# Moving the residual's scaling and a sum of squares of the first MLP from VectorE to GpSimd

**Trace summary.** How to read it: one execution, slowest core, us unless ns; L and a number is a source line. 1 busy time by engine, 2 the same in 40 slices (tenths; PEclk the granted TensorE clock), 3 DMA queues, 4 the chain that set the end, 5 groups by cost and what they waited for, 6 DMA issues and landing times.

```text
span 953.0 us, 15487 instructions; the slowest of 8 cores (952.0 to 953.0 us)
## 1 busy us (share of the span) xinstructions
PE 940.1 (99%) x6001; PEld 890.9 (93%) x6001; DVE 710.3 (75%) x1229; ACT 505.5 (53%) x919; POOL 16.0 (2%) x33
## 2 busy tenths in 40 slices
PE   9999999999999999999999999999999999999997
PEld 7799999999999999999999999999988899978885
DVE  5875676766789887797769866989843366689896
ACT  5612333444467633674357534775434455589985
POOL 0100000010000000000000000000000010000000
PEclk9999999999999999999999999999999999999999
DMA  8621111243212222223222321222274164299994
GB/s 253 189 67 45 45 61 52 67 128 116 67 45 90 89 89 67 70 88 110 68 67 96 105 87 48 89 89 89 67 224 141 45 174 172 70 312 312 341 321 166
DMA packets 32520, 114.77 MB, mean 120 GB/s; under 512 B 3920, under 2 KB 5072, under 8 KB 32320
## 3 DMA queue, kind: packets, MB, share of 16 engines
q1 hardware_dynamic: 29808, 103.30, 33.5%
q0 software_dynamic: 2496, 10.47, 3.7%
q10 hardware_dynamic: 144, 0.02, 0.0%
HBM read 113.25 MB, written 0.52 MB: 119 GB/s over the span
## 4 chain that ended last, share of the span: by engine, by line
PE 88%; DVE 6%; ACT 2%; issue 2%; DMA 1%; SPq 1%; DVEq 0%; ACTq 0%
PE PS L758 20%; PE PS L583 19%; PE PS L596 18%; PE PS L790 18%; PE PS L939 5%; PE PS L588 2%; DMA M<-x_in 1%; DVE W_lo L1866 1%; DVE X L1980 1%; DVE R L1604 1%; PE PS L1009 1%; PE PS L996 1%; PE PS L638 1%; DVE raw L1855 1%; PE PS L981 1%
## 5 line engine op out<-in xcount | busy, mean ns | idle before, releaser
L790 PE MATMUL PS<-A_hi,W_hi 128*128 128x320 f32 x384 | 118.8, 309 | 0.4 <-DVE X L1980 0.4
L790 PE MATMUL PS<-A_hi,W_lo 128*128 128x320 f32 x384 | 118.7, 309 | 0.0
L790 PE MATMUL PS<-A_lo,W_hi 128*128 128x320 f32 x384 | 118.4, 308 | 0.0
L1866 DVE TENSOR_TENSOR W_lo<-raw,W_hi 128x512 fp32r<-128x512 f32 (+1 forms) x160 | 84.8, 554 | 16.0 <-ACT W_hi L1133 9.5
L1150 ACT CAST W_hi<-raw 128x1024 fp32r<-128x1024 f32 x51 | 53.3, 1047 | 60.3 <-PE PS L583 29.8
L1588 DVE TENSOR_TENSOR W_lo<-raw,W_hi 128x1024 fp32r<-128x1024 f32 x51 | 62.2, 1221 | 27.5 <-ACT W_hi L1150 26.8
L1980 DVE TENSOR_TENSOR X<-X,PS 128x320 f32<-128x320 f32 x128 | 60.4, 484 | 27.3 <-PE PS L790 26.2
L758 PE MATMUL PS<-G_lo,W_hi 128*128 128x320 f32 x256 | 79.0, 309 | 0.0
L758 PE MATMUL PS<-G_hi,W_hi 128*128 128x320 f32 x256 | 79.0, 309 | 0.0
L758 PE MATMUL PS<-G_hi,W_lo 128*128 128x320 f32 x256 | 78.9, 308 | 0.0
L1118 ACT ACTIVATE W_hi<-raw 128x512 fp32r<-128x512 f32 x96 | 60.1, 633 | 27.1 <-PE PS L790 24.8
(11 more groups left out here) (334 smaller groups left out, 2477.4 us busy)
## 6 DMA issues: line engine op xcount, KB each, us to landing
raw<-weights SPq DMA_DIRECT2D x129, 512.0 KB, 3.7
X<-weights SPq DMA_DIRECT2D x24, 512.0 KB, 11.6
in_g<-weights SPq DMA_DIRECT2D x16, 512.0 KB, 11.3
spare<-weights SPq DMA_DIRECT2D x9, 512.0 KB, 12.2
M<-weights SPq DMA_DIRECT2D x9, 512.0 KB, 11.7
M<-bias_in POOLq DMA_DIRECT2D x13, 320.0 KB, 10.3
X<-x_in SPq DMA_DIRECT2D x8, 320.0 KB, 9.3
X<-x_in POOLq DMA_DIRECT2D x8, 320.0 KB, 9.2
```

The source lines that it names most:

```text
L790: last = pe.matmul(down_ps(i, bank), down_w(fb, i, name, w)[:, P * m:P * (m + 1)], b, start=start and m == 0 and p == 0, stop=(m == len(ti ...
L1866: last = dve.tensor_tensor(lo, of(name), hi, ALU.subtract)
```

**Timings so far.**

| what | value |
|---|---|
| median of 3 runs | 954.25 us |
| the profiled execution, its time and its span | 954.89 us, 953.0 us |
| TensorE (PE) busy | 940.1 us, 99% |
| VectorE (DVE) busy | 710.3 us, 75% |
| ScalarE (ACT) busy | 505.5 us, 53% |
| GpSimd (POOL) busy | 16.0 us, 2% |
| granted TensorE clock of the cores | 0.998 to 0.999 |

**Computes.**

```python
D_MODEL, SEQ, DEPTH, D_FF = 1024, 1024, 2, 4096

def rms_norm(x, g):
    return x * lax.rsqrt(jnp.mean(x * x, axis=-1, keepdims=True) + 1e-6) * g

def squared_relu_mlp(h, w1, w2):
    return jnp.square(jax.nn.relu(h @ w1)) @ w2

def reference(x, ...):
    for layer in range(DEPTH):
        h = rms_norm(x, mix_norm[layer])
        x = x + (retention_pool_mixer(h, ...) if layer % 2 == 0 else chunk_attention(h, ...))
        x = x + squared_relu_mlp(rms_norm(x, ffn_norm[layer]), w_ffn_in[layer], w_ffn_out[layer])
    return rms_norm(x, final_norm)
```

**Change tried.** GpSimd multiplies X by the inverse square of the norm's factor, quarter by quarter, and VectorE's additions of the first block wait for the quarter they need. ScalarE makes the two rows that are multiplied by after the product M6 instead of M7 of the last pair on the way up. In the last block GpSimd adds up the squares of the next norm. VectorE's order in the way down is changed: splits of weights, `next_tile` of the odd tile and `next_low` move to other places between the additions. Three semaphores are replaced by one that counts in threes.

```diff
+SCALED_AT = {0: 1, 1: 2, 2: 3, 7: 4}
...
+            def scale_quarters(i):
+
+                for k, half in ((2 * i, 0), (2 * i + 1, 1), (2 * i, 1), (2 * i + 1, 0)):
+                    quarter = X[:, k, HW * half:HW * (half + 1)]
+                    pool.tensor_tensor(quarter, quarter, scale_rows[half], ALU.mult).then_inc(x_scaled, 1)
+
+            pool.wait_ge(scale_kept, 2)
+            for i in range(PAIRS_FB):
+                scale_quarters(i)
+
+            for k in range(KT):
+                pool.wait_ge(sq_ready, 2 * KT + k + 1)
+                if k == 0:
+                    pool.tensor_copy(SS2, c1[0]).then_inc(ss_added, 1)
+                else:
+                    pool.wait_ge(ss_added, 2 * KT + k)
+                    pool.tensor_tensor(SS2, SS2, c1[k % 2], ALU.add).then_inc(ss_added, 1)
...
-                    if fb == 0 and i == AT[3, "M7"]:
+                    if fb == 0 and i == AT[3, "M6"]:
...
-                        if fb == FB - 1 and n == 1 and i:
+                        if fb == FB - 1 and n == 3 and i:
                             next_tile(2 * i - 1)
...
+                if fb == 0 and n in SCALED_AT:
+                    dve.wait_ge(x_scaled, 4 * i + SCALED_AT[n])
...
-                add_squares(2, k, WIN)
-
-            def scale_pair(i):
-
-                dve.wait_ge(scale_kept, 2)
-                for k in (2 * i, 2 * i + 1):
-                    for half in (0, 1):
-                        last = dve.tensor_tensor(quarter(k, half), quarter(k, half), scale_rows[half], ALU.mult)
-                link(last)
...
-                    if fb == 0 and (j, name) == (3, "M3"):
-                        scale_pair(0)
                 for i in range(PAIRS_FB):
                     a, b = 2 * i, 2 * i + 1
                     x = down_item(fb, i + 1, 0)
-                    final = fb == FB - 1
+                    final, more = fb == FB - 1, x < ITEMS * FB
                     down_add(fb, i, 0, a, 0, 0, ALU.subtract, "M1")
-                    if i:
-                        split_item(x - 1)
-                        if x < ITEMS * FB:
-                            first_sum(x)
+                    if more and i:
+                        first_sum(x)
                     down_add(fb, i, 1, b, 1, 2, ALU.subtract, "M5")
...
                     if final and i:
-                        next_low(2 * i - 2)
+                        next_tile(2 * i - 1)
+                    if i:
+                        split_item(x - 1)
                     down_add(fb, i, 2, a, 1, 0, ALU.subtract, "M6")
                     if i == 0:
                         tile_lo(fb, KT - 1)
-                        down_add(fb, i, 4, b, 1, 0, ALU.add, "M7")
                         split_item(x - 2)
                         split_item(x - 1)
+                        down_add(fb, i, 4, b, 1, 0, ALU.add, "M7")
+                    if more:
+                        split_item(x)
+                    if i == 0:
                         down_add(fb, i, 3, a, 0, 1, ALU.add, "S11")
-                    if x < ITEMS * FB:
-                        split_item(x)
-                    if x < ITEMS * FB and i:
+                    if final and i:
+                        next_low(2 * i - 2)
+                    if more:
                         split_item(x + 1)
...
-                    if fb == 0 and i + 1 < PAIRS_FB:
-                        scale_pair(i + 1)
                     down_add(fb, i, 7, b, 0, 0, ALU.add, "S21")
-                    if final:
+                    if not more:
                         next_tile(b)
-                    if x >= ITEMS * FB:
                         split(U_K1 + 1)
```

More of the change, by code:

```diff
@@ L460, in trunk @@
         up_hi, up_ready, up_done, up_sum = sem("up_hi"), sem("up_ready"), sem("up_done"), sem("up_sum")
-        down_read, scale_kept = sem("down_read"), sem("scale_kept")
+        down_read, scale_kept, x_scaled = sem("down_read"), sem("scale_kept"), sem("x_scaled")
         h_even, h_diff_hi, h_sum_ready = sem("h_even"), sem("h_diff_hi"), sem("h_sum_ready")
@@ L466, in trunk @@
         diff_scaled, b22_scaled, b2_hi, b2_ready = sem("diff_scaled"), sem("b22_scaled"), sem("b2_hi"), sem("b2_ready")
-        t_made, t_hi, t2_ready, t3_ready, t4_ready = (
-            sem("t_made"), sem("t_hi"), sem("t2_ready"), sem("t3_ready"), sem("t4_ready"))
+        t_made, t_hi, t_ready = sem("t_made"), sem("t_hi"), sem("t_ready")
         n_turned, n_hi, n_ready = sem("n_turned"), sem("n_hi"), sem("n_ready")
@@ L754, in product @@
                     if ready is not None and fb == 0 and j == 0:
-                        pe.wait_ge(ready, m + 1)
+                        pe.wait_ge(*ready(m))
                     hi, lo = of(m)
@@ L848, in _ @@
                             pe.wait_ge(c21_made, pair - 1)
-                        product(fb, j, name, 0, True, lambda m: left(2 * m), first_ready)
+                        product(fb, j, name, 0, True, lambda m: left(2 * m), lambda m: (first_ready, m + 1))
                     if name == "M5":
@@ L852, in _ @@
                             pe.wait_ge(c12_made, pair - 1)
-                        product(fb, j, name, 2, True, lambda m: right(2 * m), first_ready)
+                        product(fb, j, name, 2, True, lambda m: right(2 * m), lambda m: (first_ready, m + 1))
                     if name == "M2":
@@ L856, in _ @@
                             pe.wait_ge(q_read, pair - 1)
-                        product(fb, j, name, 1, True, lambda m: left(2 * m + 1), b2_ready)
+                        product(fb, j, name, 1, True, lambda m: left(2 * m + 1), lambda m: (b2_ready, m + 1))
                     if name == "M6":
                         pe.wait_ge(q_kept, pair + 1)
-                        product(fb, j, name, 0, False, lambda m: summed(0, m), t2_ready)
+                        product(fb, j, name, 0, False, lambda m: summed(0, m), lambda m: (t_ready, 3 * m + 1))
                     if name == "M3":
@@ L865, in _ @@
                         pe.wait_ge(u_kept, pair + 1)
-                        product(fb, j, name, 0, False, lambda m: summed(1, m), t3_ready)
+                        product(fb, j, name, 0, False, lambda m: summed(1, m), lambda m: (t_ready, 3 * m + 2))
                     if name == "M4":
                         pe.wait_ge(c22_made, pair + 1)
-                        product(fb, j, name, 0, False, lambda m: summed(2, m), t4_ready)
+                        product(fb, j, name, 0, False, lambda m: summed(2, m), lambda m: (t_ready, 3 * m + 3))
                     if fb == 0 and (j, name) == (0, "M7"):
@@ L1597, in add_squares @@
             def add_squares(v, k, width):
-                of, total = (SQ, SQ1, c1)[v][k % 2][:, 0:width], (SS2 if v == 2 else R)[:, 0:width]
+                of, total = (SQ, SQ1)[v][k % 2][:, 0:width], R[:, 0:width]
                 dve.wait_ge(sq_ready, KT * v + k + 1)
@@ L1907, in sum_inputs @@
                                          op1=ALU.subtract).then_inc(t_made, 1)
-                for i, ready in enumerate((t2_ready, t3_ready, t4_ready)):
+                for i in range(3):
                     if i == 1:
@@ L1914, in sum_inputs @@
                     dve.tensor_tensor(T_lo[:, i, m, :], t_sum[i], T_hi[:, i, m, :].bitcast(F32),
-                                      ALU.subtract).then_inc(ready, 1)
+                                      ALU.subtract).then_inc(t_ready, 1)
             for k in range(KT):
@@ L2084, in _ @@
                         down_add(fb, i, 4, b, 1, 0, ALU.add, "M7")
-                    else:
-                        split_item(x + 1)
                     if final and i:
                         next_low(2 * i - 1)
-                    if x < ITEMS * FB:
+                    if more:
                         split_item(x + 2)
```

**Predicted.** The prediction took TensorE to bound the kernel: removing waits of 2.1 + 1.3 = 3.4 us would give 950.9 us. With about a third to a half lost to GpSimd's reading, it forecast 952.3 us, range 950.2 to 957.5 us.

**Effect.** Change in run time: +0.58%.

The changed kernel took 959.67 us, the median of five runs (959.38 to 961.25); the kernel before took 954.38 us beside it. The ratio is 1.0058, with a 95% interval of 1.0045 to 1.007: within 2%, and clearly slower. The profiled execution has a span of 957.9 us; that of before had 953.0 us.

The account below looks back on a forecast made before the run.

Parts of the forecast that it names:

- TensorE bounds the kernel and stands still only behind VectorE's additions: First MLP: TensorE busy nearly the whole span, waiting for residual additions 2.1 us in the first block, 1.3 us in the last.
- The ceiling of 3.4 us: First and last block: at most 2.1 + 1.3 = 3.4 us of TensorE's waits can come off, giving 950.9 us.
- GpSimd could be several times slower than VectorE and still keep pace: Residual scaling: GpSimd may take 3.6 us per quarter, eight times VectorE's 0.43 us; VectorE not expected to wait for it.
- the weight and the size of the loss: Held-up VectorE instructions: net loss given one chance in four, ending at 957.5 us; partial loss of the gain likelier than none.
- the mechanism: While GpSimd reads its operands, VectorE's instructions with two operands in SBUF are held up, in stretches where VectorE is full.
- a third to a half of the 3.4 us: Share of the gain taken as lost to GpSimd's reading, making 952.3 us the likeliest time.
- the bad case: Full VectorE stretches: the removed 1.71 + 1.62 us comes back about twice, ending at 957.5 us; one chance in four.
- the reordering gains nothing where TensorE never waits: VectorE's changed order: no gain wherever TensorE has no wait.
- the 1.3 us of waits: Last block of the first MLP: TensorE's waits for VectorE's residual additions, 1.3 us, counted as removable.

**Why the prediction was wrong.**

It forecast 952.3 us with a range up to 957.5 us, and the kernel took 959.67 us against 954.38 us. The cause: GpSimd's sixteen multiplications of the residual, which read SBUF and were run one behind the other for 18 us beside a VectorE that had no room, made VectorE's instructions with two operands in SBUF up to 2.6 times as long (0.42 to 1.10 us for 128x256), and the first block grew by 5.99 us. With the scaling alone put back on VectorE the kernel took 953.94 us, faster than the one before (955.9 us on that chip, ratio 0.9979); with the scaling alone moved to GpSimd it took 962.01 us (1.0067); with GpSimd writing the same quarters without reading (and the scaling left out), the slow instructions were gone and it took 952.23 us (0.9961).

- That TensorE bounds the kernel and stands still only behind VectorE's additions, 2.1 us in the first block and 1.3 us in the last, was right of the kernel before. The ceiling of 3.4 us that was added up from these waits came out in its sum, but not in its parts. With the reading taken out of GpSimd's work TensorE did not wait in the first block. The block was 3.05 us shorter than before, 0.95 us more than the waits counted; the last way down was only 0.46 us shorter (54.55 us, from 627.60 to 682.15 us, where it took 55.01 us). That the two add up to 3.5 us is luck.
- That GpSimd could be several times slower than VectorE and still keep pace was right. It took 0.87 to 1.45 us for a quarter where VectorE takes about 0.43 us, and in the first block no wait of VectorE was ended by GpSimd.
- The step that failed is the weight and the size of the loss. The prediction named the mechanism, that GpSimd's reading holds up VectorE's instructions with two operands in SBUF, but gave a net loss one chance in four and took a third to a half of the 3.4 us as lost. It sized the bad case by what was removed: twice 3.3 us come back, a net loss of 3.3 us. The kernel lost 5.3 us. The loss does not follow from what is removed, but from what VectorE does while GpSimd reads, which was splitting weights and activations with both operands in SBUF: ten instructions in a row, the same in both kernels, took 4.56 us before (316.35 to 320.91 us) and 9.48 us after (315.67 to 325.15 us). TensorE waited 1.58 us for one of them and 4.16 us for an addition behind them.
- A term was missing: after the wait of 4.16 us TensorE ran at the lower of its two clock levels, 1.2 GHz (granted clock 0.50 in 328 to 332 us, 1.00 again from 336 us). From 328.48 to 334.57 us 22 matmuls started 0.27 us apart, where at 2.4 GHz they start 0.147 us apart: 6.1 us for 3.2 us. Against the 103.78 us that the first block takes without a wait, the kernel before lost 3.05 us, of which 2.10 us were waits; the changed kernel lost 9.04 us, of which 5.74 us were waits (1.58 + 4.16) and about 2.9 us the lower clock. The rest, 0.95 and 0.4 us, is lost around the waits; as the ends of matmuls are modelled, these parts are good to some tenths. The other cores bear the clock's part out: one waited just as long, but its granted clock was 0.61 in 328 to 332 us and 0.96 in 332 to 336 us (0.50 and 0.67 on the slowest core), and its first block grew by 5.10 us instead of 5.99 us.
- That the reordering gains nothing where TensorE never waits held: the middle blocks took 253.18 us before and after. In the first block, where it did wait, the new order (with the scale rows made earlier) was worth something: with the scaling on VectorE in both, it took 105.38 us for 106.83 us, and waits of 2.1 us became 1.2 us.
- In the last block the sum of squares on GpSimd and the new order together brought 0.50 us, not the 1.3 us of waits; no run parts the two. The same holding up shows there: VectorE's `next_tile` takes 0.82 us alone and 2.15 us beside one of GpSimd's additions. The two timelines, of the changed kernel:

```profile
664.09 1.57 POOL L569 TENSOR_TENSOR M<-M 128x640 f32<-128x640 f32 x1 [5.97 <-ACT M L1173]
```

```profile
659.91 0.82 DVE L2005 TENSOR_TENSOR X<-X,R 128x640 f32<-128x640 f32 x1
...
664.20 2.15 DVE L2005 TENSOR_TENSOR X<-X,R 128x640 f32<-128x640 f32 x1
```

Here TensorE's waits stay at 0.9 us: there are only eight operations of GpSimd, with 2.3 to 6.0 us of idle time between them, and each holds up one or two instructions of VectorE.

The Trainium skill (SBUF — State Buffer, Who interferes with whom) says that a VectorE instruction with two SBUF inputs contends with a GpSimd instruction that reads SBUF, not with one that only writes it, and that the ports which the two share are an exclusive lock. The runs agree in each part they touch: 1.10 for 0.42 us beside GpSimd's multiplications, 0.93 us beside its copy, 0.42 us beside its writes, 0.47 us unchanged with one operand in PSUM, and 2.15 us for `next_tile`, which is close to the 1.57 us of GpSimd's addition and its own 0.82 us in a row.

**What to carry to other kernels.**

Work given to an idle engine isn't free if both engines read SBUF: before moving an elementwise operation from VectorE to GpSimd, look at what VectorE does in the microseconds in which GpSimd would run, and count how many of its instructions there have both operands in SBUF. Here 16 instructions of about 0.43 us went, and in exchange VectorE ran at about half its speed (ten instructions in 9.48 us for 4.56 us) where GpSimd's 18 us of reading met it. The rows suggest placing GpSimd's operations where VectorE idles or has an operand in PSUM, and apart from each other; no run here tried that for the scaling.

**What the runs showed of the hardware.**

- GpSimd's multiplications of 128x320 float32 took 0.87 to 1.45 us each beside a full VectorE, and its additions of 128x640 took 1.56 to 1.78 us. VectorE's single instructions of 128x256 with both operands in SBUF took 0.98 to 1.12 us instead of 0.42 us beside the multiplications, and those with one operand in PSUM stayed at 0.47 us.
- A copy on GpSimd, which reads one operand, holds VectorE up too: 0.93 us for 0.42 us.
- GpSimd's `memset` of 128x320, which only writes, took 0.36 us, and 48 of them in a row left VectorE's times as they were.
- A wait of TensorE can cost more than its length: the lower clock behind the wait of 4.16 us cost about 2.9 us. Rows of TensorE's timeline behind the wait of 4.16 us, in the changed kernel (start us, us; the bracket is the idle time ahead):

```profile
328.48 0.63 PE L808 MATMUL PS<-TH_hi,W_hi 128*128 128x320 f32 x1 [4.16 <-DVE X L2000]
...
329.18 0.47 PE L808 MATMUL PS<-TH_hi,W_lo 128*128 128x320 f32 x1
329.45 0.47 PE L808 MATMUL PS<-TH_hi,W_hi 128*128 128x320 f32 x1
...
334.89 0.30 PE L808 MATMUL PS<-A_hi,W_hi 128*128 128x320 f32 x1
335.03 0.31 PE L808 MATMUL PS<-A_lo,W_hi 128*128 128x320 f32 x1
```

The starts are 0.27 us apart at first and 0.14 us at the end of the fence, on instructions of the same shape.
